# Mixture-of-experts entry: another order of the input parts of two items, and token rows made by ScalarE and GpSimd

## What was changed

Item 0 takes its four input parts in the order w1 upper, w3 upper, w1 lower, w3 lower, and item 1 in the order w3 upper, w1 upper, w1 lower, w3 lower; the others keep w1 upper, w1 lower, w3 upper, w3 lower. The order in which these pieces are fetched follows, and so does the count that ScalarE's tanh waits for. Of the four token rows, VectorE still makes the first; the other three are scaled by ScalarE, out of PSUM into `htok`, and GpSimd adds the shift in place. ScalarE also reports the three banks free. VectorE waits for the first exponential before the first score and for the second before the second, where it waited for both.

```diff
+IN_PARTS = ((6, 1), (6, 0), (7, 1), (7, 0))
+IN_ORDER = [(0, 2, 1, 3), (2, 0, 1, 3)] + [(0, 1, 2, 3)] * (ITEMS - 2)
+TANH_PARTS = [max(order.index(0), order.index(1)) + 1 for order in IN_ORDER]
...
+        def row_part(n):
+
+            return n // 2, slice(512 * (n % 2), 512 * (n % 2) + 512)
...
-            fixed = [(e, part) for p in range(FIXED_ITEMS) for part in range(4) for e in ITEM_EXPERTS[p]]
+            fixed = [(e, part) for p in range(FIXED_ITEMS) for part in IN_ORDER[p] for e in ITEM_EXPERTS[p]]
...
-                    for part in range(4):
+                    for at, part in enumerate(IN_ORDER[p]):
                         for j in range(many):
-                            if p or many * part + j >= early[layer]:
+                            if p or many * at + j >= early[layer]:
                                 fetch(expert(p, j, part))
...
+                pool.wait_ge(s_wide_in, 48 * (layer + 1))
+                pool.wait_ge(s_tokens_ready, 4 * layer + 1)
+                for i, n in enumerate(TURN_ORDER[1:]):
+                    g, cols = row_part(n)
+                    pool.wait_ge(s_rows_scaled, 3 * layer + i + 1)
+                    pool.tensor_tensor(htok[:, g, cols], htok[:, g, cols], wide_shift[g][:, cols],
+                                       ALU.add).then_inc(s_tokens_ready, 1)
...
-                            moe_in(layer, 0, ((6, 1),))
+                            moe_in(layer, 0, (0,))
...
-            def moe_in(layer, p, parts=((6, 1), (6, 0), (7, 1), (7, 0))):
+            def moe_in(layer, p, at=range(4)):
 
                 many = len(ITEM_EXPERTS[p])
-                for b, half in parts:
+                for b, half in (IN_PARTS[IN_ORDER[p][n]] for n in at):
...
-                        moe_in(layer, 0, ((6, 0), (7, 1), (7, 0)))
+                        moe_in(layer, 0, range(1, 4))
...
+                for i, n in enumerate(TURN_ORDER[1:]):
+                    g, cols = row_part(n)
+                    sc_e.wait_ge(s_tokens_turned, 4 * layer + i + 2)
+                    sc_e.activation(htok[:, g, cols], bank[TURN_BANK[n]][:, :], ACT.Copy,
+                                    scale=token_inv[:, g:g + 1]).then_inc(s_rows_scaled, 1)
+                for i, n in enumerate(TURN_ORDER[1:]):
+                    sc_e.wait_ge(s_rows_scaled, 3 * layer + i + 1)
+                    sc_e.sem_inc(s_bank_free[TURN_BANK[n]], 1)
...
-                    sc_e.wait_ge(s_weights_used, ff_end(layer, p) - 2 * len(ITEM_EXPERTS[p]))
+                    sc_e.wait_ge(s_weights_used, ff_end(layer, p) - (4 - TANH_PARTS[p]) * len(ITEM_EXPERTS[p]))
...
-                token_rows(1)
-                dve.wait_ge(s_route_scalar, 3 * layer + 3)
+                link(token_rows(TURN_ORDER[0]))
+                dve.sem_inc(s_tokens_ready, 1)
+                dve.sem_inc(s_bank_free[TURN_BANK[TURN_ORDER[0]]], 1)
                 for g in range(GROUPS):
+                    dve.wait_ge(s_route_scalar, 3 * layer + g + 2)
                     last = stt(sel_[:, g, :], H("b_router"), red[:, 2 + g:3 + g], e_[:, g, :], ALU.mult,
                                ALU.add)
...
                 dve.wait_ge(s_chosen, layer + 1)
-                rows_free(1)
-                token_rows(3)
...
-                rows_free(3)
...
                 places(0)
-                token_rows(0)
-                token_rows(2)
-                rows_free(0)
-                rows_free(2)
```

More of the change, by code:

```diff
@@ L438, in trunk_program @@
         s_tokens_ready = sem("tokens_ready")
+        s_rows_scaled = sem("rows_scaled")
         s_ident_in = sem("ident_in")
@@ L2271, in token_rows @@
                 def token_rows(n):
-                    g, cols = n // 2, slice(512 * (n % 2), 512 * (n % 2) + 512)
+                    g, cols = row_part(n)
                     dve.wait_ge(s_tokens_turned, 4 * layer + TURN_ORDER.index(n) + 1)
[L2275 to L2281, removed]
+                    return stt(htok[:, g, cols], bank[TURN_BANK[n]][:, :], token_inv[:, g:g + 1],
+                               wide_shift[g][:, cols], ALU.mult, ALU.add)
                 dve.wait_ge(s_wide_in, 48 * (layer + 1))
```

## The program it belongs to

```python
def moe(h, w_router, b_router, w1, w3, w2):
    scores = jax.nn.softmax((h @ w_router).astype(jnp.float32), axis=-1)
    sel = scores + b_router.astype(jnp.float32)
    grp = sel.reshape(sel.shape[:-1] + (N_GROUPS, EXP_PER_GROUP))
    gscore = lax.top_k(grp, TOP_K)[0].sum(-1)
    gidx = jnp.argmax(gscore, axis=-1)
    ...
    _, eidx = lax.top_k(masked, TOP_K)
    ...
    a = jnp.einsum('bld,edf->blef', h, w1)
    b = jnp.einsum('bld,edf->blef', h, w3)
    act = jax.nn.silu(a) * b * gate[..., None].astype(h.dtype)
    return jnp.einsum('blef,efd->bld', act, w2)

# in trunk_layer
h2 = rms_norm(x, p['norm2']) * (1 + sc2) + sh2
x = x + g2 * moe(h2, w_router, b_router, p['moe_w1'], p['moe_w3'], p['moe_w2'])
```

## Where the time went without the edit

| what | before |
| --- | --- |
| time, median of 3 runs | 1116.53 us (1115.17 to 1116.80) |
| profiled execution: its time, its span | 1114.29 us, 1112.4 us |
| mean granted TensorE clock | 0.996 of full speed |
| busy share: TensorE matmul, VectorE, ScalarE, GpSimd | 97%, 48%, 19%, 4% |
| chain that ended last, by engine | PE 92%, DMA 3%, DVE 3%, ACT 2% |
| mean HBM traffic over the span | 313 GB/s |
| traffic in slices 13 to 21 of 40 (layer 0's experts) | 405 to 422 GB/s, but 388 in slice 14 |

### One profiled run, no edit

The page is one execution under the profiler, slowest core; times in us unless marked ns, Lnnn a source line. Parts: engine busy times, 40 slices in busy tenths (PEclk is TensorE's granted clock), DMA queues, the critical chain, the costliest instruction groups (busy, mean ns, idle before and its releaser), DMA issues.

```text
span 1112.4 us, 15622 instructions
## 1 busy us (share of the span) xinstructions
PE 1076.5 (97%) x5992; PEld 762.2 (69%) x5992; DVE 537.0 (48%) x1175; ACT 211.3 (19%) x448; POOL 41.4 (4%) x84
## 2 busy tenths in 40 slices
PE   6999999999999999999999999999999999999995
PEld 5678888888887445554358888888888854454443
DVE  2279987678755411221153786656643461111103
ACT  3251013232002100221033201132310310000001
POOL 0001110000000000000000111000000000000000
PEclk9999999999999999999999999999999999999999
DMA  9757975774599999999992487468456879999993
GB/s 378 310 209 266 315 266 202 275 303 172 205 416 405 388 404 422 421 422 419 419 417 112 157 326 277 182 252 320 187 235 250 329 322 421 420 422 421 419 420 128
DMA packets 58383, 351.25 MB, mean 316 GB/s; under 512 B 7248, under 2 KB 7424, under 8 KB 23232
## 3 DMA queue, kind: packets, MB, share of 16 engines
q1 hardware_dynamic: 54144, 337.75, 76.1%
q0 software_dynamic: 4160, 12.44, 3.0%
HBM read 345.95 MB, written 2.65 MB: 313 GB/s over the span
## 4 chain that ended last, share of the span: by engine, by line
PE 92%; DMA 3%; DVE 3%; ACT 2%; issue 1%; DVEq 0%; POOL 0%; SPq 0%; ACTq 0%; POOLq 0%
PE bank L948 27%; PE bank L1264 18%; PE bank L1291 9%; PE bank L1134 7%; PE bank L943 5%; PE bank L1155 5%; PE bank L1312 5%; PE bank L1247 5%; PE bank L959 2%; DMA cst<-in_consts 1%; DMA ring<-in_weights 1%; PE bank L932 1%; PE bank L1079 1%; PE bank L1017 1%; DVE par_rinv_condT L2094 1%
## 5 line engine op out<-in xcount | busy, mean ns | idle before, releaser
L948 PE MATMUL bank<-h,ring 128*128 128x256 f32 x992 | 219.1, 380 | 0.0
L948 PEld LDWEIGHTS bank<-h,ring 128*128 128x128 f32 x992 | 187.0, 190 | 27.4 <-issue 2.6
L1908 DVE SCALAR_TENSOR_TENSOR ring<-ring 128x1024 f32<-128x1024 f32 x160 | 189.6, 1222 | 16.6 <-DMA ring<-in_mod_weights 6.5
L1264 PE MATMUL bank<-ring,gates 128*32 128x512 f32 (+2 forms) x488 | 112.2, 593 | 2.0 <-ACTq L1772 2.0
L1264 PE MATMUL bank<-lent,gates 128*32 128x512 f32 (+2 forms) x432 | 106.7, 594 | 0.7 <-ACT gates L1747 0.7
L948 PE MATMUL bank<-h,spare_room 128*128 128x256 f32 x480 | 106.1, 380 | 0.0
L948 PEld LDWEIGHTS bank<-h,spare_room 128*128 128x128 f32 x480 | 90.5, 190 | 13.1 <-issue 1.1
L1264 PEld LDWEIGHTS bank<-ring,gates 128*32 128x32 f32 (+2 forms) x488 | 33.8, 122 | 53.0 <-issue 50.5
L2422 DVE COPY uc_zt_dsum<-bank 128x512 f32<-128x512 f32 x14 | 9.7, 692 | 105.9 <-PE bank L1291 105.9
L1264 PEld LDWEIGHTS bank<-lent,gates 128*32 128x32 f32 (+2 forms) x432 | 31.0, 122 | 39.8 <-issue 38.7
L1312 PEld LDWEIGHTS bank<-gates,uc_zt_dsum 128*128 128x128 f32 x224 | 41.4, 190 | 21.1 <-issue 16.1
(11 more groups left out here) (309 smaller groups left out, 1397.0 us busy)
## 6 DMA issues: line engine op xcount, KB each, us to landing
ring<-in_experts SPq DMA_DIRECT2D x74, 1024.0 KB, 17.3
ring<-in_weights SPq DMA_DIRECT2D x62, 1024.0 KB, 9.7
lent<-in_experts SPq DMA_DIRECT2D x59, 1024.0 KB, 14.1
ring<-in_mod_weights SPq DMA_DIRECT2D x80, 512.0 KB, 5.3
spare_room<-in_weights SPq DMA_DIRECT2D x22, 1024.0 KB, 8.4
spare_room<-in_experts SPq DMA_DIRECT2D x19, 1024.0 KB, 17.5
h<-in_experts SPq DMA_DIRECT2D x9, 1024.0 KB, 16.3
uc_zt_dsum<-in_experts SPq DMA_DIRECT2D x9, 1024.0 KB, 12.4
```

What stands on the lines that cost most here:

```text
L948: last = pe.matmul(bank[b][:, c * TOK:(c + 1) * TOK], w[:, k, c * P:(c + 1) * P], h[:, k, :], start=(k == 0), stop=(k == KT - 1))
L1264: last = pe.matmul(bank[b][rows, :], hgat[:, 4 * half + f, rows], w[j][:, f, :], start=(half == 1 and f == 0), stop=(half == 0 and f == 3) ...
L1908: last = dve.scalar_tensor_tensor(out, w, 0.5, cond_wide[:, c, :], ALU.mult, ALU.mult, accum_out=mod_all[:, of, row, c:c + 1])
```

## Timing with the edit

About level: a run takes 0.46% more time than it did.

The changed kernel takes 1121.38 us (median of four runs, 1119.65 to 1122.74) against 1115.85 us (1114.5 to 1116.8) for the kernel before, run beside it: the ratio is 1.0046, with a 95% interval of 1.0032 to 1.0060. It is slower by about 5 us.

The account below looks back on a forecast made before the run. TensorE was taken to set the expert stage's pace, with DMA saturated there. Gains of 0.4, 0.69 and about 1.0 us made 2.1 us a layer, 4.2 in all; 3 us remained after give-back: 1113.6 us, range 1110.8 to 1118.2.

Parts of the forecast that it names:

- the rival case: Router: GpSimd's adds hold the read path of VectorE's two-input operations; choice about 2.9 us later a layer, 1118.5 us; chance a third.
- Router chain and gather: Before the expert stage: one score starts early and the 0.75 us token-row operation leaves the chain; 0.4 us gained a layer.
- the earlier score: Router chain: one score starts before both exponentials are done; 0.2 us gained.
- The two waits at items 0 and 1: Expert-stage entry: item 0's 0.69 us idle time goes, and about 1.0 of the 1.25 us at item 1.
- What weights give back: Expert stage, DMA saturated: layer 0 gives back about a third of all gains when weights land no sooner; 3 us remain.
- The token rows: Beside the router: ScalarE takes 0.6 us a row, GpSimd's additions 1.1 us each; three end near 356, needed before about 357.8.

## Afterwards

### Why the prediction was wrong

**The main cause.** The forecast was 1113.6 us, with a range of 1110.8 to 1118.2 us; the time is 1121.38 us. The changed kernel is slower because three of the token rows are shifted by additions on GpSimd, which run exactly while VectorE chooses the experts. While an addition (1.25 us) ran, a VectorE operation with two operands in SBUF did not finish before it. A comparison of 0.20 us became 1.11 us and two multiply-compares of 0.36 us became 2.31 us, 2.86 us more together, and the choice came 2.8 us later in each layer. With the additions alone taken out of the changed kernel (three rows then lack their shift) it took 1112.69 us, 0.9976 of the time before, against 1.0046 with them. With fills that only write SBUF in their place (the shift is missing there too) it took 1112.12 us, 0.9967. The Trainium skill (SBUF — State Buffer, Who interferes with whom) says that a VectorE instruction with two SBUF inputs contends with a GpSimd instruction that reads SBUF, not with one that only writes it; it calls the port pair that they share an exclusive lock, for which the order of issue decides who blocks. The trace agrees: the three drawn-out operations end 0.02 to 0.05 us after the three additions.

**The step that failed.** The sum took the overlap as free: it put nothing for what GpSimd's additions do to VectorE's chain beside them, so that the change had gains only, 2.1 us a layer. The prediction knew the rival case, in which the additions hold up VectorE's two-input operations, and priced it at 2.9 us a layer, close to the 2.8 us measured. But it gave that case one chance in three and left it out of the sum, and its range ended at 1118.2 us, short of the 1118.5 us that it worked out for this case. By its own estimate the three additions of 1.1 us end near 356 us, so they begin near 352.7 us and lie across the choice of experts, which ran from 352.49 to 354.23 us in the kernel before.

**What the rival case itself lacked.** Its time was 1118.5 us, and the result is 3 us beyond it. The missing term is TensorE's clock. TensorE waited 1.28 us for the choice before and 4.1 us after, and then ran the next matmuls at 0.50 of full speed (1.2 GHz), from 357 to 360 us in layer 0: the ten dummy passes took 2.48 us instead of 1.36 us. With 24 dummy matmuls instead of 8 ahead of the choice the clock stayed at 1.00, the choice came just as late, and the kernel took 1117.83 us, 1.0020 (1.0010 to 1.0029) of the time before. That is the rival case without the clock; the difference to 1.0046, about 2.9 us with an uncertainty of some 1.9 us, is the price of the clock. The traces bear it out: at full clock the dummy passes and the gather's first 24 matmuls took 1.43 and 1.63 us less in the two layers, and item 1 started 1.44 and 1.61 us earlier.

**The gains were sized well, in part by luck.** Router chain and gather: 0.4 us a layer forecast; without the additions the gather starts 0.26 us earlier. Of that 0.05 us is the choice, so the earlier score was worth less than the 0.2 us put on it. The two waits at items 0 and 1: 0.7 and 1.0 us forecast, 1.76 us together measured with the new order alone. With the additions out, item 1 starts 2.28 us earlier in each layer (2.1 us forecast). The 0.26 us beyond the sum of these are the gather's first 24 matmuls, which took 2.68 us instead of 2.94 us and which nobody forecast; that the total comes so near is luck.

**What weights give back.** The forecast took about a third of the gains off again, all of it in layer 0, because the weights would land no sooner. Without the additions 4.6 us were won by item 1 in the two layers, and the two stages together ended 3.15 us earlier, so about a third did come back; with the order alone 1.85 of 3.53 us did. But it came back in both layers, and mostly in layer 1 without the additions (1.3 us). In the changed kernel late weights add to the loss. In layer 1 the first fetch behind item 0's first used part is issued 20.51 us after the router's first matmul instead of 16.53 us, and near the end of the stage TensorE stands still for 0.76 and 0.31 us that the kernel before did not have. Item 1 started 2.2 us late there, the stage ended 3.47 us late. That the 0.76 us are a late weight is argued, since the trace names no releaser; for the 0.31 us it names the expert weights. The same holds for what came back without the additions and with the order alone: the trace names the expert weights for 0.3 us of it in each.

**The token rows were in time.** Three scalings by ScalarE of about 0.6 us and three additions, 1.25 us each where 1.1 us had been estimated, ended at 355.8 us, near the forecast of 356 us.

**The accounts.** From the two stages, in one profiled execution of each kernel: with fills in place of the additions, -3.2 us against the kernel before; the late choice with the clock kept by 24 dummy matmuls, +6.8 us (from -3.2 to +3.6); the lower clock, +2.2 us (to +5.8). Of the 6.8 us, 5.8 us are there when item 1 starts. The span grew by 5.4 us.

### What to carry to other kernels

Before work is moved from VectorE to GpSimd, look at what VectorE runs in that very stretch: here each two-operand step on SBUF, of 0.2 us alone, was held until the GpSimd addition beside it had ended, and three additions of 1.25 us cost that chain 2.8 us. Move such work to a stretch in which VectorE waits anyway. And when a change may lengthen TensorE's idle time, price the matmuls behind it at both clocks; dummy work must cover the new wait, not the old one.

### What the runs showed of the hardware that was not expected

GpSimd's queued additions went on without a gap (353.33, and the end of the third at 355.80), and VectorE got just one two-operand step done per addition: two multiply-compares that took 0.36 us together took 1.09 and 1.22 us. The three additions, 3.70 us in all, therefore cost the chain 2.86 us.

The wait of 4.1 us cost TensorE more than its own length: in layer 0 of the changed kernel the granted clock was 0.50 from 357 to 360 us, with TensorE busy throughout, and 0.92 in the next microsecond. With the new token rows and the old order of parts, the rows of layer 1 show 0.50 from 898 to 904 us, and the first gather's 24 matmuls took 4.40 us instead of 2.94 us.
